# Interleaving the samples' attention and the second S5 with the SwiGLU product by product

## The diff under test

The four engines' SwiGLU generators get a flag `fine`. With it a gate product and its up product are two main steps, so `f1a` has 68 main steps where it had 46, and `f3a[:2]` 48 where it had 32. Beside `f1a` the prompt's attention yields twice per step (`spaced`) and the samples' steps go singly. Beside `f3a[:2]` norm, S5 inputs and scan go singly, with six extra yields over the scan (`stretched`), and the outputs in twos. The counts of products, of side steps and of instructions stay the same.

```diff
+def spaced(steps):
+    for _ in steps:
+        yield
+        yield
+
+def stretched(steps, long):
+    for i, _ in enumerate(steps):
+        yield
+        if i in long:
+            yield
...
-def ffn_sync(T, sp, Q):
+def ffn_sync(T, sp, Q, fine):
     for i, d, u, o in Q.steps():
-        load_pieces(T, sp, u + AHEAD + (2 if d is None else 1))
+        load_pieces(T, sp, u + AHEAD + 1)
+        if d is None:
+            if fine:
+                yield
+            load_pieces(T, sp, u + AHEAD + 2)
         yield
...
 (ffn_tensor)
                 columns_times(...).then_inc(T.w_used.h, 1)
+                if fine and s == 0:
+                    yield
...
 (ffn_scalar)
         round_piece(T, act, u + LEAD)
         if d is None:
+            if fine:
+                yield
             act.wait_ge(T.w_used.h, u + 1)
             act.activation(T.gate..., ACT.Tanh, scale=0.5)
...
 (ffn_vector)
         rest_piece(T, dve, u + LEAD)
         if d is None:
+            if fine:
+                yield
             rest_piece(T, dve, u + 1 + LEAD)
...
 (ffn_gpsimd)
+        if fine and d is None:
+            yield
         yield
...
-        def slowly(steps):
-            return paced(steps, [s for s in range(AttendSamples.STEPS) if s >= 8 and s % 8 < 4])
...
         def beside_b(norm, s5):
-            first = Norm.STEPS - 2
-            return paced(norm_and_s5(norm, s5), range(first, first + S5Group.INPUTS))
+            scan = Norm.STEPS - 2 + S5Group.INPUTS
+            return stretched(paced(norm_and_s5(norm, s5), range(scan + S5Group.SCAN)), range(scan, scan + 12, 2))
...
 (sync; the other engines alike)
-            weave(ffn(ffn_sync, sp, f1a), after(after(idle(att_b.STEPS - 4), samples.begin(sp)), slowly(samples.sync(sp))))
+            weave(ffn(ffn_sync, sp, f1a, True), after(after(idle(2 * att_b.STEPS - 4), samples.begin(sp)), samples.sync(sp)))
...
-            weave(ffn(ffn_sync, sp, f3a[:2]), beside_b(idle(Norm.STEPS), s5_b.sync(sp, O)))
+            weave(ffn(ffn_sync, sp, f3a[:2], True), beside_b(idle(Norm.STEPS), s5_b.sync(sp, O)))
...
 (tensor; scalar and vector alike)
-            weave(ffn(ffn_tensor, pe, f1a), after(att_b.tensor(pe), slowly(samples.tensor(pe))))
+            weave(ffn(ffn_tensor, pe, f1a, True), after(spaced(att_b.tensor(pe)), samples.tensor(pe)))
```

More of the change, by code:

```diff
@@ L375, in steps, with ffn_tensor @@
             yield None, d, self.u + 2 * n + d, self.o + 2 * n + d
-def ffn_sync(T, sp, Q):
+def ffn_sync(T, sp, Q, fine):
     for i, d, u, o in Q.steps():
-        load_pieces(T, sp, u + AHEAD + (2 if d is None else 1))
+        load_pieces(T, sp, u + AHEAD + 1)
[3 more added lines that the diff above has]
+            load_pieces(T, sp, u + AHEAD + 2)
         yield
-def ffn_tensor(T, pe, Q):
+def ffn_tensor(T, pe, Q, fine):
     F, g = Q.F, Q.g
@@ L401, in ffn_tensor, with ffn_scalar @@
         yield
-def ffn_scalar(T, act, Q):
+def ffn_scalar(T, act, Q, fine):
     g = Q.g
@@ L413, in ffn_scalar, with ffn_vector @@
         yield
-def ffn_vector(T, dve, Q):
+def ffn_vector(T, dve, Q, fine):
     F, g = Q.F, Q.g
@@ L445, in ffn_vector, with ffn_gpsimd @@
         yield
-def ffn_gpsimd(T, pool, Q):
+def ffn_gpsimd(T, pool, Q, fine):
     for i, d, u, o in Q.steps():
@@ L2777, in layers, with ffn @@
         block = ctx.enter_context(nc.Block())
-        def ffn(of, eng, parts):
+        def ffn(of, eng, parts, fine=False):
             for part in parts:
-                yield from of(T, eng, part)
+                yield from of(T, eng, part, fine)
         def store_columns(pe, g):
@@ L2863, in _ @@
             weave(ffn(ffn_tensor, pe, f2b), N4A.tensor(pe))
-            weave(ffn(ffn_tensor, pe, f3a[:2]), beside_b(N3B.tensor(pe), s5_b.tensor(pe)))
+            weave(ffn(ffn_tensor, pe, f3a[:2], True), beside_b(N3B.tensor(pe), s5_b.tensor(pe)))
             run(out_tensor(T, pe, OB2))
@@ L2878, in _ @@
             weave(project_scalar(T, act, PB1), N1A.scalar(act))
-            weave(ffn(ffn_scalar, act, f1a), after(att_b.scalar(act), slowly(samples.scalar(act))))
+            weave(ffn(ffn_scalar, act, f1a, True), after(spaced(att_b.scalar(act)), samples.scalar(act)))
             weave(project_scalar(T, act, PB2), N2A.scalar(act))
@@ L2886, in _ @@
             weave(ffn(ffn_scalar, act, f2b), N4A.scalar(act))
-            weave(ffn(ffn_scalar, act, f3a[:2]), beside_b(N3B.scalar(act), s5_b.scalar(act)))
+            weave(ffn(ffn_scalar, act, f3a[:2], True), beside_b(N3B.scalar(act), s5_b.scalar(act)))
             run(out_scalar(T, act, OB2))
@@ L2905, in _ @@
             weave(project_vector(T, dve, PB1), N1A.vector(dve))
-            weave(ffn(ffn_vector, dve, f1a), after(att_b.vector(dve), slowly(samples.vector(dve))))
+            weave(ffn(ffn_vector, dve, f1a, True), after(spaced(att_b.vector(dve)), samples.vector(dve)))
             weave(project_vector(T, dve, PB2), N2A.vector(dve))
@@ L2913, in _ @@
             weave(ffn(ffn_vector, dve, f2b), N4A.vector(dve))
-            weave(ffn(ffn_vector, dve, f3a[:2]), beside_b(N3B.vector(dve), s5_b.vector(dve)))
+            weave(ffn(ffn_vector, dve, f3a[:2], True), beside_b(N3B.vector(dve), s5_b.vector(dve)))
             run(out_vector(T, dve, OB2))
@@ L2933, in _ @@
             weave(project_gpsimd(T, pool, PB1, O), N1A.gpsimd(pool))
-            weave(ffn(ffn_gpsimd, pool, f1a), after(idle(att_b.STEPS), slowly(samples.gpsimd(pool))))
+            weave(ffn(ffn_gpsimd, pool, f1a, True), after(idle(2 * att_b.STEPS), samples.gpsimd(pool)))
             ret_s.clear_blocks(pool, ((T.sa_valued, BP), (T.acc_added, N2A.added + KT - 1)))
@@ L2943, in _ @@
             weave(ffn(ffn_gpsimd, pool, f2b), N4A.gpsimd(pool))
-            weave(ffn(ffn_gpsimd, pool, f3a[:2]), beside_b(N3B.gpsimd(pool), s5_b.gpsimd(pool)))
+            weave(ffn(ffn_gpsimd, pool, f3a[:2], True), beside_b(N3B.gpsimd(pool), s5_b.gpsimd(pool)))
             run(out_gpsimd(T, pool, OB2))
```

## The program it belongs to

```python
for layer in range(2):
    x = layer_norm(ALPHA * x + 0.5 * swiglu(x, *ffn1[layer]))
    if layer % 2 == 0:
        q, k, v, ... = split(x @ w_in)
        attn = moba(q, k, v)          # samples: 1024 cached keys and values in 8 pages of a pool, by a page table
        ret = retention(...)
        mix = concat(attn, silu(g) * group_norm(ret)) @ w_out
    else:
        s = associative_scan(lam_bar, x @ b_bar)        # 64 groups x 64 complex states
        g = gelu(real(s @ c) + x * d)
        mix = (g @ w_out) * sigmoid(g @ w_gate)
    x = layer_norm(ALPHA * x + mix)
    x = layer_norm(ALPHA * x + 0.5 * swiglu(x, *ffn2[layer]))
# swiglu(x) = (silu(x @ w_gate) * (x @ w_up)) @ w_down, 1024 -> 2816 -> 1024
```

## Baseline

| | before |
|---|---|
| median of 3 runs | 2528.83 us (2525.87 to 2530.12) |
| profiled execution, own time | 2529.85 us |
| its span in the trace | 2528.2 us |
| TensorE busy (PE) | 2406.3 us, 95% |
| VectorE busy (DVE) | 1628.0 us, 64% |
| ScalarE busy (ACT) | 1086.1 us, 43% |
| GpSimd busy (POOL) | 458.9 us, 18% |
| chain that ended last | PE 78%, DVE 12%, issue 3%, ACT 3%, DMA 2% |
| mean DMA rate | 165 GB/s |

### One profiled run, no edit

How to read it: one execution, slowest core, us unless ns; L and a number is a source line. 1 busy time by engine, 2 the same in 40 slices (tenths; PEclk the granted TensorE clock), 3 DMA queues, 4 the chain that set the end, 5 groups by cost and what they waited for, 6 DMA issues and landing times.

```text
span 2528.2 us, 46326 instructions
## 1 busy us (share of the span) xinstructions
PE 2406.3 (95%) x18811; PEld 2268.4 (90%) x18811; DVE 1628.0 (64%) x2536; ACT 1086.1 (43%) x1663; POOL 458.9 (18%) x532
## 2 busy tenths in 40 slices
PE   7999999999998999999999999999999889999998
PEld 6988998999787777789999999999999889999997
DVE  4787776665764555567686566466656585587555
ACT  3433455433553333443254534554433537354333
POOL 4896800002100111200111101021001000121000
PEclk9999999999999999999899999999999999999999
DMA  8667776445346777644566556555555556555553
GB/s 179 176 177 190 205 198 192 125 117 143 116 136 207 221 239 226 164 123 128 142 175 175 164 148 208 169 153 150 154 149 148 169 165 215 156 158 146 150 150 96
DMA packets 676278, 417.31 MB, mean 165 GB/s; under 512 B 31555, under 2 KB 639683, under 8 KB 676067
## 3 DMA queue, kind: packets, MB, share of 16 engines
q1 hardware_dynamic: 669538, 393.98, 54.1%
q0 software_dynamic: 6528, 20.37, 2.5%
HBM read 395.51 MB, written 18.78 MB: 164 GB/s over the span
## 4 chain that ended last, share of the span: by engine, by line
PE 78%; DVE 12%; issue 3%; ACT 3%; DMA 2%; SPq 2%; POOL 0%; POOLq 0%; ACTq 0%; DVEq 0%
PE ps L256 21%; PE ps L257 20%; PE ps L258 20%; DVE w_lo L251 4%; PE ps L881 2%; PE ps L882 2%; PE ps L883 2%; ACT w_hi L242 2%; PE ps L2280 1%; PE ps L1593 1%; PE ps L1642 1%; DMA w_raw<-in_ffn_w_up 1%; DVE x L531 1%; PE ps L1614 1%; DVE h_lo L435 1%
## 5 line engine op out<-in xcount | busy, mean ns | idle before, releaser
L251 DVE TENSOR_TENSOR w_lo<-w_raw,w_hi 128x1024 fp32r<-128x1024 f32 (+1 forms) x648 | 825.0, 1278 | 623.9 <-ACT w_hi L242 620.9
L256 PE MATMUL ps<-x_hi,w_hi 128*128 128x256 f32 (+1 forms) x3200 | 969.3, 303 | 49.4 <-DVE w_lo L251 35.9
L257 PE MATMUL ps<-x_lo,w_hi 128*128 128x256 f32 (+1 forms) x3200 | 955.9, 299 | 0.0
L258 PE MATMUL ps<-x_hi,w_lo 128*128 128x256 f32 (+1 forms) x3200 | 955.5, 299 | 0.0
L242 ACT ACTIVATE w_hi<-w_raw 128x1024 fp32r<-128x1024 f32 (+1 forms) x648 | 669.6, 1035 | 553.8 <-PE ps L258 399.5
L256 PEld LDWEIGHTS ps<-x_hi,w_hi 128*128 128x128 f32 x3200 | 616.2, 193 | 68.4 <-DVE w_lo L251 53.6
L257 PEld LDWEIGHTS ps<-x_lo,w_hi 128*128 128x128 f32 x3200 | 616.7, 193 | 1.1 <-issue 0.2
L258 PEld LDWEIGHTS ps<-x_hi,w_lo 128*128 128x128 f32 x3200 | 616.1, 193 | 0.0
L256 PE MATMUL ps<-h_hi,w_hi 128*128 128x256 f32 (+1 forms) x1408 | 423.9, 301 | 12.3 <-DVE w_lo L251 9.5
L257 PE MATMUL ps<-h_lo,w_hi 128*128 128x256 f32 (+1 forms) x1408 | 414.5, 294 | 0.0
L258 PE MATMUL ps<-h_hi,w_lo 128*128 128x256 f32 (+1 forms) x1408 | 414.4, 294 | 0.0
(11 more groups left out here) (263 smaller groups left out, 2192.8 us busy)
## 6 DMA issues: line engine op xcount, KB each, us to landing
w_raw<-in_ffn_w_gate SPq DMA_DIRECT2D x176, 512.0 KB, 4.2
w_raw<-in_ffn_w_up SPq DMA_DIRECT2D x176, 512.0 KB, 3.9
w_raw<-in_ffn_w_down SPq DMA_DIRECT2D x128, 512.0 KB, 4.0
w_raw<-in_w_in_ab SPq DMA_DIRECT2D x56, 512.0 KB, 4.0
w_raw<-in_ffn_w_down SPq DMA_DIRECT2D x64, 384.0 KB, 3.5
arena<-in_cache_k SPq DMA_DIRECT2D x64, 256.0 KB, 4.2
arena<-in_cache_v POOLq DMA_DIRECT2D x64, 256.0 KB, 4.8
w_raw<-in_w_out_ab SPq DMA_DIRECT2D x16, 512.0 KB, 3.9
```

The source lines that it names most:

```text
L251: dve.tensor_tensor(T.w_lo[:, u % RING, 0:n], T.w_raw[:, u % RAW, 0:n], T.w_hi[:, u % RING, 0:n].bitcast(F32), ALU.subtract).then_inc(T.w_ ...
L256: pe.matmul(out, w_hi, m_hi, start=first, stop=False)
L257: pe.matmul(out, w_hi, m_lo, start=False, stop=False)
L258: return pe.matmul(out, w_lo, m_hi, start=False, stop=last)
```

## Measured

New time over old: 1.0128, so slower.

| | before | after |
|---|---|---|
| median, beside each other on one chip | 2527.62 us (4 runs) | 2560.26 us (4 runs) |
| ratio | | 1.0128, 95% interval 1.0113 to 1.0143 |
| profiled execution, own span | 2528.2 us | 2561.2 us |
| TensorE busy | 2406.3 us | 2423.8 us |
| VectorE busy | 1628.0 us | 1628.5 us |

The kernel is 33 us slower. The starts in the lower rows say where. The stage of the prompt's and the samples' attention (`f1a`) grew from 336.8 to 378.3 us, by 41.5 us. The stage of the second S5 gave 9.5 us back: the kernel after is 43.1 us late where the late projection begins and 33.6 us late behind the S5. Outside these two stages the traces run alike, to within 2 us.

The account below looks back on a forecast made before the run. TensorE was taken to bound most of the span, VectorE the second S5's scan. From 2528.8 us, 7 us for the scan and 3 us for the samples' attention came off, giving 2519 us, range 2507 to 2531.

Parts of the forecast that it names:

- The step that failed: Samples' attention, 775 to 850 us: a side step between gate and up leaves smaller lumps on ScalarE and VectorE; 3 us gained.
- The other side that was named: Samples' SwiGLU: gate's release behind the long softmax, TensorE waiting 2 to 3 us per four pairs; 2535 us; slower: chance 0.12.
- The step that held: Second S5's scan: spread over about 20 products, VectorE is 9 us short instead of 16; about 7 us back.

## Afterwards

### Why the prediction was wrong

2519 us had been forecast, with a range of 2507 to 2531, and the kernel took 2560.26 us, 1.3% more than before.

**Main cause.** When a gate product and its up product become two steps, a side step comes between them on every engine. On ScalarE and VectorE it now stands ahead of tanh and silu, and silu releases the bank that the next gate product needs; beside the attention there are only two banks. The prompt attention is spaced over two main steps, so its softmax lands in this place at each of the eight gate products of the SwiGLU's first part. From its scores to the matmul behind silu it is 5.85 us, against an up product of 2.84 us. TensorE waited 30.8 us for silu in this stage where it had waited 7.6, and seven waits of 3.1 us on average lay beside the prompt's attention. With tanh and silu put ahead of the side step, and TensorE's order untouched, the kernel took 2513.6 us, 15.7 us less than the kernel before, where the changed kernel took 32.6 us more: 48 us come back.

**The step that failed** was the one on the attention: that a side step between gate and up leaves smaller lumps on ScalarE and VectorE, worth 3 us. It looked at loads and not at who waits for whom. The stage lost 41.5 us. As a price of the finer weaving alone the 3 us were not far off: with silu ahead of the side step the stage took 4.3 us less than before, and with both attentions' steps moved behind the up product 7.9 us less.

**The other side that was named** had the right mechanism and the wrong place. It put the chain ahead of the gate's release in the samples' softmax, one step in eight, at 2 to 3 us for each of four pairs, and gave 2535 us. The prompt's attention, which has a softmax in each of its first eight steps, it left at "perhaps at the start too", without a price. The runs give both their price: with the prompt's steps alone moved behind the up product the kernel took 2525.0 us, 4.3 us less than the kernel before, so 37 us came back; with the samples' moved as well it took 2512.6 us, another 12.5 us. So the samples' part was about the 8 to 12 us that had been put on it, though as two waits, of 5.9 and 3.0 us, and not as four. The prompt's part, three times that, was left out of the sum.

**The clock was left out of the price.** Of the 41.5 us, 24 are waits: TensorE's waits in the stage add up to 45.6 us after and 21.5 before. Nearly all of the rest is clock. Of the seven waits of about 3 us beside the prompt's attention, five are followed at once or within ten matmuls by matmuls at half speed; behind the other two, of 2.84 and 3.30 us, the matmuls stay at full speed. TensorE's timeline shows it right behind the wait of 2.85 us at 734.79 us in the changed kernel:

```profile
734.79 0.36 PE L271 MATMUL ps<-x_hi,w_hi 128*128 128x256 f32 x1 [2.85 <-DVE gate L450]
...
735.98 0.41 PE L272 MATMUL ps<-x_lo,w_hi 128*128 128x256 f32 x1
736.20 0.41 PE L273 MATMUL ps<-x_hi,w_lo 128*128 128x256 f32 x1
...
738.87 0.28 PE L271 MATMUL ps<-x_hi,w_hi 128*128 128x256 f32 x1
738.99 0.28 PE L272 MATMUL ps<-x_lo,w_hi 128*128 128x256 f32 x1
```

They start 0.21 us apart and then 0.12 again, the two levels of 1.2 and 2.4 GHz. As an estimate, the clock's shares give 150 x 0.10 + 200 x 0.04 = 23 us lost from 700 to 1050 us after and 150 x 0.05 = 7.5 before, which is 15.5 us more; with the 24 of waits that is 40 of the 41.5. The Trainium skill, in "TensorE: Matmul & The Clock Gate", section "What's actually happening", says that the array's clock has two states, 1.2 GHz when idle and 2.4 GHz when busy, with nothing between; the trace agrees, with matmuls that start either 0.12 or 0.21 us apart, and shares like 0.90 as means over both.

**The step that held** was the S5's scan. VectorE was to be less short of time once the scan lay beside six down products and 14 others: 16 us short before and 9 after, so that 7 us come back. With this half of the change alone the kernel took 2521.3 us, 8.0 us less than before (ratio 0.9972, 0.9961 to 0.9984), and TensorE's wait for split weights in the scan fell from 11.3 to 1.1 us. The difference came out well, though TensorE's waits were smaller than both shortages, and 3.5 us of those that are left are waits for silu, which the sum did not have.

**Rivals that fell.** That the wider spacing or TensorE's new order costs the time: both are kept in the kernel with silu first, which is faster than the one before. That the weights come late because a side step stands between the two pieces: silu first keeps that too. TensorE did wait 6.2 us for split weights in the changed kernel, and with silu first not at all; what these two waits hang on was not tested by itself. With the second weight piece rounded and split ahead of the side step, and tanh and silu still behind it, the kernel took 2530.4 us: shortening the chain by these 2.2 us took the average wait from 3.1 to 1.4 us and brought 30 of the 48 us back. A softmax ahead of silu is thus dear by what the whole chain exceeds the up product, and of the excess of 3.0 us in this kernel 2.2 were the weight piece's preparation.

### What to carry to other kernels

When a side sequence is woven in more finely, look at every place that it can now come to stand in, and ask on each engine what of the main sequence is behind it and who waits for that; the release of a scarce buffer goes ahead of the side step. The price is the chain from the side step's input to the release, less the work that the bound engine has meanwhile, times how often the two meet; a period of two against a period of two makes them meet every time, and a shift by one step undoes it. In the S5's half, 3.5 us of waits for silu may be left to be had by the same cure; no run tried it. Where TensorE is the bound, add the clock: here 15 us on 24 us of waits.

### What the hardware showed

After an idle time of 2.85 us on TensorE the granted clock went to its lower level soon after work had begun again: matmuls first started 0.12 us apart, and then 16 times 0.21 us apart, from 735.3 to 738.8 us. An idle time of 3.30 us in the same kernel, before 791.6 us, was followed by none at the lower level in the 24 matmuls behind it. In the kernel with the weight piece prepared ahead of the side step there were as many waits for the gate beside the prompt's attention. Behind six of them, of 0.8 to 1.8 us, the next 24 matmuls all ran at full speed, and behind the one of 2.47 us some 14 ran at half speed. Its clock from 700 to 850 us was 0.97, better than the kernel before had it (0.95).
